# Memory keys and values between up-projection blocks, own-token projections beside the first norm

### Which function is being tuned?

```python
x = layer_norm(ALPHA * x + 0.5 * swiglu(x, ffn1_w_in, ffn1_w_down), ln1_g, ln1_b)      # D_FF = 2816
proj = x @ w_in            # c_q 384, c_kv 256, k_pe 32, fq fk fv 512 each, f_logit 8, mq 512, gates 3 x 1024
q = rope(rms_norm(c_q) @ w_uq); k, v = rms_norm(c_kv) @ w_ukv, rope(k_pe)
o_mla = causal_attention(q, k, v)                       # 8 heads
o_fox = causal_attention(fq, fk, fv, cumsum(log_sigmoid(f_logit + b_f)))   # 8 heads
mk, mv = split(mem @ mem_w_kv)                          # 256 memory tokens, 4 heads of 128
o_mem = softmax(mq @ mk.T * 128 ** -0.5) @ mv
g = sigmoid(gates + b_gate)
x = layer_norm(ALPHA * x + (g0 * (o_mla @ w_br_mla) + g1 * (o_fox @ w_br_fox) + g2 * (o_mem @ w_br_mem)) @ w_out,
               ln2_g, ln2_b)
x = layer_norm(ALPHA * x + 0.5 * swiglu(x, ffn2_w_in, ffn2_w_down), ln3_g, ln3_b)
```

### What was edited?

The memory keys and values are computed during the up projection: one `mk` block behind each of the up-projection steps 4 to 7, one `mv` block behind each of steps 8 to 11, in PSUM banks 4 to 7. The weight array keeps its order; a new list `FROM` gives the order of use. Behind the down projection TensorE now goes straight into `STEPS`, in which the latent query (`cq`), memory query (`mq`), first gate (`g0`) and forget-attention query (`fq`) projections stand first, with the turns of tiles 2 and 3 (`turn2`, `turn3`) among them. The gates that follow move up by one place each, and the first branch projection `br0` stands ahead of the last keys and the values (`fk2`, `fk3`, `fv_0` to `fv_3`). The first 15 own-token blocks have buffers that are free before the down projection ends. Buffer addresses, and the steps at which ScalarE and VectorE do their part of this, follow: the logarithm of the forget gates stands behind `ssk`, the split of the latent keys behind `uq`.

```diff
-STEPS = ["cq", "mq", "ckv0", "cqF", "ckv1", "ssq", "mqF", "kf", "ssk", "fq", "L0", "uq", "L1", "fqF", "g0_0",
-         "T0", "uqF", "V0", "T1", "g0_1", "V1", "uK0", "uK1", "uK2", "uK3", "uV0", "uV1", "uV2", "uV3",
-         "g1_0", "L2", "g1_1", "T2", "L3", "fk0", "V2", "T3", "L4", "g2_0", "V3", "T4", "L5", "fk1", "V4", "T5", "g2_1",
-         "V5", "fk2", "fk3", "fv_0", "L6", "fv_1", "T6", "L7", "fv_2", "L8", "T7", "fv_3", "L9", "V6", "T8", "br0",
-         "T9", "V7", "V8", "V9", "br1", "br2"]
+STEPS = ["cq", "mq", "turn2", "g0_0", "mqF", "turn3", "g0_1", "fq", "ckv0", "cqF", "ckv1", "ssq", "fqF", "kf", "ssk", "L0", "uq", "L1",
+         "g1_0", "T0", "uqF", "V0", "T1", "g1_1", "V1", "uK0", "uK1", "uK2", "uK3", "uV0", "uV1", "uV2", "uV3",
+         "L2", "g2_0", "T2", "L3", "fk0", "V2", "T3", "L4", "g2_1", "V3", "T4", "L5", "fk1", "V4", "T5", "br0",
+         "V5", "fk2", "fk3", "fv_0", "L6", "fv_1", "T6", "L7", "fv_2", "L8", "T7", "fv_3", "L9", "V6", "T8", "br1",
+         "T9", "V7", "V8", "V9", "br2"]
...
+MEM_AFTER = 4
+FROM, USED, USES = [], {}, {}
...
+for _f in range(NF):
+    use(f"up{_f}", [B["up1"] + 2 * _f, B["up1"] + 2 * _f + 1])
+    if MEM_AFTER <= _f < MEM_AFTER + 4:
+        use(f"mk{_f - MEM_AFTER}", [B["mk"] + _f - MEM_AFTER])
+    elif MEM_AFTER + 4 <= _f < MEM_AFTER + 8:
+        use(f"mv{_f - MEM_AFTER - 4}", [B["mv"] + _f - MEM_AFTER - 4])
...
-        V_FREE, A_FIRST, Q_FREE = B["cq"], B["cq"] + 10, B["cq"] + 16
-        E_FREE, A_FREE, X_FREE = B["uK0"] + 16, B["uK0"] + 34, B["fv_3"] + 24
+        K_FREE, V_FREE = USED["cq"] + 1, USED["cq"] + 15
+        A_FIRST, K_LAST = USED["cq"] + 24, USED["g1_0"]
+        E_FREE, A_FREE, X_FREE, P_FREE = USED["uK0"] + 24, USED["uK0"] + 34, USED["fv_3"] + 24, USED["a2"]
...
+            def memory_keys(j):
+                pe.wait_ge(mT_lo, 1)
+                if j >= 2:
+                    pe.wait_ge(mem_ev, j - 1)
+                feature_block(USED[f"mk{j}"], 4 + j % 2, (mThi, mTlo), M)
...
             for f in range(FIRST // 2, NF):
...
+                if MEM_AFTER <= f < MEM_AFTER + 4:
+                    memory_keys(f - MEM_AFTER)
+                elif MEM_AFTER + 4 <= f < MEM_AFTER + 8:
+                    memory_values(f - MEM_AFTER - 4)
...
-            pe.wait_ge(mT_lo, 1)
-            for j in range(4):
-                if j % 2 == 0:
-                    pe.wait_ge(t_lo, j // 2 + 1)
-                feature_block(B["mk"] + j, j, (mThi, mTlo), M)
-                if j == 1:
-                    turn_tile(2)
...
+                if st[:4] == "turn":
+                    turn_tile(int(st[4]))
+                elif st in ("cq", "mq", "fq"):
+                    own_chunks(uses_of(st), xq, QL if st == "cq" else NB, bank)
...
+                    if st == "ckv0":
+                        pe.wait_ge(t_lo, NT)
+                    feature_block(USED[st], bank, (x1hi, x1lo))
```

More of the change, by code:

```diff
@@ L98, in blocks_of, with use, uses_of @@
     return range(B[name], B[name] + COUNT[name])
+MEM_AFTER = 4
+FROM, USED, USES = [], {}, {}
+def use(name, blocks):
+    USED[name], USES[name] = len(FROM), len(blocks)
+    FROM.extend(blocks)
+for _f in range(NF):
[4 more added lines that the diff above has]
+        use(f"mv{_f - MEM_AFTER - 4}", [B["mv"] + _f - MEM_AFTER - 4])
+for _name, _count in BLOCK_ORDER:
+    if _name not in ("up1", "mk", "mv"):
+        use(_name, [B[_name] + _i for _i in range(_count)])
+def uses_of(name):
+    return range(USED[name], USED[name] + USES[name])
 def last_of(name):
-    return B[name] + COUNT[name] - 1
+    return USED[name] + USES[name] - 1
 WIDTH = {}
 for _name, _width in (("cq", 2 * QL), ("uq", HEADS * QK_MLA), ("a2", 2 * UP2_CHUNKS[2]), ("b2", 2 * UP2_CHUNKS[2])):
-    for _n in blocks_of(_name):
+    for _n in uses_of(_name):
         WIDTH[_n] = _width
-SPLIT = [n for name in B for n in blocks_of(name)
-         if name in ("up1", "dn1", "mk", "mv", "uK0", "kf") or name[:3] in ("ckv", "fv_") or name[:2] == "fk"]
+SPLIT = [n for name in USED for n in uses_of(name)
+         if name in ("dn1", "uK0", "kf") or name[:3] in ("ckv", "fv_") or name[:2] in ("up", "mk", "mv", "fk")]
 GROUPS = []
 for _s in STEPS:
-    if _s[0] in "LTV":
+    if _s[0] in "LTVt":
         continue
@@ L124 @@
 GROUPS += ["out"] + [f"{ab}{j}" for j in range(len(UP2_CHUNKS)) for ab in "ab"] + ["dn2"]
-BANK = {g: (i + 2) % 4 for i, g in enumerate(GROUPS)}
+BANK = {g: i % 4 for i, g in enumerate(GROUPS)}
 BY_VECTOR = {g for g in GROUPS if g in ("cqF", "fv3") or g[:2] in ("uV", "br") or g[0] in "gb"}
@@ L190, in layer_program @@
         xstage = at("xstage", [P, KD, S], F32, 32)
-        mThi = at("mThi", [P, KD, M], F32R, 32)
-        mTlo = at("mTlo", [P, KD, M], F32R, 40)
+        mThi = at("mThi", [P, KD, M], F32R, 56)
+        mTlo = at("mTlo", [P, KD, M], F32R, 64)
         Kfox = at("Kfox", [P, HEADS, S], F32, 32)
@@ L204, in layer_program @@
         res = at("res", [P, 2, D], F32, 96)
-        memstage = at("memstage", [P, KD, M], F32, 96)
-        lng = at("lng", [P, D], F32, 104)
-        lnb = at("lnb", [P, D], F32, 108)
+        memstage = at("memstage", [P, KD, M], F32, 48)
+        lng = at("lng", [P, D], F32, 32)
+        lnb = at("lnb", [P, D], F32, 36)
         merged = at("merged", [P, NB], F32, 82)
@@ L211, in layer_program @@
         gates = at("gates", [P, 3, NB], F32, 108)
-        mk = at("mk", [P, MEM_HEADS, M], F32, 114)
-        mv = at("mv", [P, 2, 512], F32, 118)
+        mk = at("mk", [P, MEM_HEADS, M], F32, 140)
+        mv = at("mv", [P, 2, 512], F32, 144)
         Vfox = at("Vfox", [P, NT, S], F32, 122)
@@ L232, in layer_program @@
         rinv = at("rinv", [P, 2], F32, 138 + (CONSTS + 48) / 256)
-        prob = at("prob", [P, 2, S], F32, 140)
-        probT = at("probT", [P, 2, S], F32, 144)
+        prob = at("prob", [P, 2, S], F32, 114)
+        probT = at("probT", [P, 2, S], F32, 118)
         Qmem = at("Qmem", [P, MEM_HEADS, OWN], F32, 148)
@@ L241, in layer_program @@
         seen = at("seen", [P, S], F32, 155)
-        angle = at("angle", [P, S], F32, 140)
-        turns = at("turns", [P, S], F32, 142)
-        pos = at("pos", [P, S], I32, 144)
+        angle = at("angle", [P, S], F32, 157)
+        turns = at("turns", [P, S], F32, 112)
+        pos = at("pos", [P, S], I32, 114)
         kf = at("kpe_and_forget", [P, S], F32, 159)
@@ L282, in layer_program @@
         raw_at |= {f"x{i}": 48 + 4 * i for i in range(8)} | {f"a{i}": 84 + 4 * i for i in range(6)}
-        raw_at |= {f"m{i}": 114 + 4 * i for i in range(2)} | {f"v{i}": 122 + 4 * i for i in range(2)}
+        raw_at |= {f"m{i}": 140 + 4 * i for i in range(2)} | {f"p{i}": 114 + 4 * i for i in range(2)}
+        raw_at |= {f"k{i}": 40 + 4 * i for i in range(2)} | {"v0": 122, "u0": 128}
         RAW = {k: at(f"raw_{k}", [P, 1024], F32, o) for k, o in raw_at.items()}
@@ L299, in raw_places @@
             places = named("s", 6) + named("r", 4)
-            if n < B["cq"] or n >= E_FREE:
+            if n < USED["cq"] or n >= E_FREE:
                 places += named("e", 6)
-            if n >= E_FREE:
-                places += named("m", 2)
[L304 to L308, removed]
+            elif n < USED["ckv0"]:
+                places += named("e", 4)
+            if K_FREE <= n < K_LAST:
+                places += named("k", 2)
+            if USED["cq"] <= n < USED["fv_0"]:
+                places += named("u", 1)
+            if V_FREE <= n < USED["fv_0"]:
+                places += named("v", 1)
+            if n >= V_FREE:
+                places += named("q", 2)
+            if E_FREE <= n < USED["a0"]:
+                places += named("m", 2)
+            if n >= P_FREE:
+                places += named("p", 2)
+            if USED["cq"] <= n < USED["uK0"]:
+                places += ["a5"]
+            if A_FIRST <= n < USED["uK0"]:
+                places += named("a", 5)
+            if n >= A_FREE:
                 places += named("a", 6)
@@ L325, in layer_program @@
         raw_place, raw_before, raw_lap = {}, {}, {}
-        for n in range(BLOCKS):
+        for n in range(len(FROM)):
             raw_place[n], raw_before[n] = oldest(raw_places(n), raw_place,
-                                                 lambda c: again.get(c[0], 0) if n >= B["uK0"] else 0)
+                                                 lambda c: again.get(c[0], 0) if n >= USED["uK0"] else 0)
             raw_lap[n] = sum(raw_place[m] == raw_place[n] for m in range(FIRST, n + 1))
@@ L334, in layer_program @@
             else:
-                hi_place[n], hi_before[n] = oldest(range(4 if n < B["cq"] else 2), hi_place, lambda c: 0)
+                hi_place[n], hi_before[n] = oldest(range(4 if n < USED["cq"] else 2), hi_place, lambda c: 0)
         ps = ctx.enter_context(nc.psum_tensor("ps", [P, 8, NB], F32))
@@ L347, in layer_program @@
         ln1_in, ln2_in, ln3_in = sem("ln1_in"), sem("ln2_in"), sem("ln3_in")
```

(148 more changed lines are left out.)

47 lines of the change are left out of this document (9 added, 38 removed).

### What does the profiler show before the change?

How to read it: one execution, slowest core, us unless ns; L and a number is a source line. 1 busy time by engine, 2 the same in 40 slices (tenths; PEclk the granted TensorE clock), 3 DMA queues, 4 the chain that set the end, 5 groups by cost and what they waited for, 6 DMA issues and landing times.

```text
span 633.5 us, 8116 instructions; the slowest of 8 cores (626.6 to 633.5 us)
## 1 busy us (share of the span) xinstructions
PE 611.2 (96%) x2933; PEld 442.1 (70%) x2933; DVE 153.6 (24%) x226; ACT 182.5 (29%) x272; POOL 179.9 (28%) x94
## 2 busy tenths in 40 slices
PE   8999999999999999999999989999999999799974
PEld 6888888888888888888888879675656774333411
DVE  4200000410000003113111584136733243200001
ACT  5422222223222224224222153235453233010010
POOL 0354444343444444444444187000200000100000
PEclk9999999999999999999999999999999999989998
DMA  8994223232222324933320055999899998999993
GB/s 246 294 325 134 100 100 100 99 94 90 88 97 99 100 99 136 294 136 100 98 70 0 2 135 148 299 332 282 246 300 339 316 332 231 320 323 325 327 332 107
DMA packets 38069, 120.28 MB, mean 190 GB/s; under 512 B 5008, under 2 KB 8224, under 8 KB 38032
## 3 DMA queue, kind: packets, MB, share of 16 engines
q1 hardware_dynamic: 36432, 116.73, 57.7%
q0 software_dynamic: 944, 2.40, 1.7%
q10 hardware_dynamic: 656, 0.66, 0.3%
HBM read 118.96 MB, written 0.26 MB: 188 GB/s over the span
## 4 chain that ended last, share of the span: by engine, by line
PE 90%; DMA 4%; DVE 3%; issue 1%; ACT 1%; SPq 1%; POOL 0%; DVEq 0%; ACTq 0%; POOLq 0%
PE ps L1080 45%; PE ps L1135 18%; PE ps L1098 13%; PE ps L1283 4%; DMA raw_e<-weights 3%; PE ps L1185 2%; PE ps L1108 2%; PE ps L1311 1%; PE ps L1260 1%; PE ps L1268 1%; PE ps L1321 1%; PE ps L1142 1%; DMA xstage<-xT 1%; PE ps L1352 1%; SPq L457 1%
## 5 line engine op out<-in xcount | busy, mean ns | idle before, releaser
L1080 PE MATMUL ps<-xhi,whi 128*128 128x512 f32 x352 | 137.9, 392 | 1.3 <-DVE wlo_s L802 1.2
L1080 PE MATMUL ps<-xlo,whi 128*128 128x512 f32 x352 | 137.5, 391 | 0.0
L496 POOL TENSOR_TENSOR wlo_s<-raw_s,whi 128x1024 fp32r<-128x1024 f32 x26 | 63.1, 2431 | 99.2 <-ACT whi L535 99.0
L496 POOL TENSOR_TENSOR wlo_e<-raw_e,whi 128x1024 fp32r<-128x1024 f32 x24 | 57.4, 2393 | 73.1 <-ACT whi L535 73.1
L1080 PEld LDWEIGHTS ps<-xhi,whi 128*128 128x128 f32 x352 | 66.4, 189 | 16.4 <-issue 2.8
L1080 PEld LDWEIGHTS ps<-xlo,whi 128*128 128x128 f32 x352 | 66.5, 189 | 13.6
L849 DVE SCALAR_TENSOR_TENSOR h<-silu,ps 128x512 f32<-128x512 f32 x22 | 15.1, 688 | 198.3 <-PE ps L1080 188.7
L496 POOL TENSOR_TENSOR wlo_r<-raw_r,whi 128x1024 fp32r<-128x1024 f32 x20 | 49.0, 2453 | 48.3 <-ACT whi L535 48.3
L1080 PE MATMUL ps<-xhi,wlo_s 128*128 128x512 f32 x144 | 56.5, 392 | 0.0
L1135 PE MATMUL ps<-whi,hhi 128*128 128x512 f32 x176 | 54.4, 391 | 0.3 <-POOL wlo_s L496 0.3
L1135 PE MATMUL ps<-whi,hlo 128*128 128x512 f32 x176 | 54.2, 389 | 0.0
(11 more groups left out here) (292 smaller groups left out, 832.0 us busy)
## 6 DMA issues: line engine op xcount, KB each, us to landing
raw_s<-weights SPq DMA_DIRECT2D x60, 512.0 KB, 10.1
raw_r<-weights SPq DMA_DIRECT2D x40, 512.0 KB, 8.3
raw_e<-weights SPq DMA_DIRECT2D x38, 512.0 KB, 8.4
raw_a<-weights SPq DMA_DIRECT2D x23, 512.0 KB, 18.5
raw_q<-weights SPq DMA_DIRECT2D x11, 512.0 KB, 15.0
raw_x<-weights SPq DMA_DIRECT2D x8, 512.0 KB, 9.0
raw_x<-weights SPq DMA_DIRECT2D x8, 384.0 KB, 17.4
raw_m<-weights SPq DMA_DIRECT2D x5, 512.0 KB, 12.9
```

What stands on the lines that cost most here:

```text
L496: nc.gpsimd.tensor_tensor(parts_of(n)[1][:], RAW[raw_place[n]][:], parts_of(n)[0][:].bitcast(F32), ALU.subtract).then_inc(w_lo_pool, 1)
L1080: ins = mm(ps[:, bank, 0:width], weights_of(w, P)[:, k, :], xp[:, k, :], start=k == 0 and i == 0, stop=k == KD - 1 and i == 2)
```

### How long did it take before?

| | |
|---|---|
| time, median of 3 runs | 636.66 us (636.39 to 638.04) |
| the profiled execution's own time | 635.74 us |
| its span on the slowest core (core 3; the 8 cores 626.6 to 633.5) | 633.5 us |
| TensorE busy | 611.2 us, 96% |
| TensorE weight loads busy | 442.1 us, 70% |
| VectorE, ScalarE, GpSimd busy | 153.6, 182.5, 179.9 us |
| moved by DMA | 120.28 MB, mean 190 GB/s |

### What did the forecast say?

TensorE, busy in nearly all of the span, was taken to set the pace; only idle or slowed time could be won. Gains of 3.6 + 3.1 = 6.7 us, less 0.7 us, gave 6 us: 630.7 us, range 624.5 to 636.

### Did it help?

New time over old: 0.9966, so close to no change.

The changed kernel takes 634.76 us (median of 20 runs, 633.33 to 637.07) where the kernel before takes 637.1 us, also the median of 20 runs. The ratio is 0.9966, 95% interval 0.9958 to 0.9974: 2.2 us faster, a little over a third of the 6 us that were forecast. Two slow runs of the kernel before (663.96 and 724.50 us) are left out of the ratio, which is why the two medians differ by a little more. The time lies inside the range; the size of the gain does not fit the sum.

What follows compares the result with a forecast made beforehand.

Steps and rivals of the forecast that it cites:

- The work itself would not change: Whole kernel: the memory projections are the same matmuls before and after, so moving them saves none of their own time.
- 3.6 us at the first norm: First norm: TensorE's 2.15 us wait for the third tile and about 1.5 us of slower clock both go.
- About 3 us at the end, from four branch blocks loaded ahead of the values: Kernel end: 2 MB less to load, 6.5 us, against 3.4 us of moved TensorE work; about 3 of 5.7 us waits go.
- the early blocks do not carry their lead to the end: 520 to 540 us: DMA share 0.84, queue short of free buffers, so the 15 early blocks' lead is mostly absorbed there.
- 0.7 us for new waits in the middle: First softmax: no longer covered by the forget-branch query projection; perhaps 0.7 us lost to new short waits.
- The feared other side: Latent key norm and first two softmaxes uncovered, 6.8 us for two projections; end keeps its waits; about 640 us; slower 0.08.

### Why was the prediction right in direction and wrong in size?

The main cause of the small gain: the order of steps took the forget-query projection away from beside the first softmax, and TensorE then waited there and, on half of the cores, ran slower behind the wait. With that one projection and its fold put back to where they had stood around the first scores, everything else as changed, the kernel took 631.23 us instead of 634.76, a ratio to the kernel before of 0.9914 (0.9898 to 0.9930) instead of 0.9966 (0.9958 to 0.9974). That is 3.3 us, more than the 2.2 us that the change kept.

- **The work itself would not change: right.** TensorE is busy 611.4 us after and 611.2 us before, with 2,933 matmul records each.
- **3.6 us at the first norm: right on core 3, from which it was read.** The 2.15 us wait for the third tile is gone, and the clock there is 1.00 where it was 0.85. Only three of the eight cores had that lower clock before, so the mean of the cores is about 2.15 + 3/8 x 1.5 = 2.7 us. The forecast gave two reasons, more loaded work beside the norm and no more weight splits on GpSimd. By the trace it is mostly the second: TensorE comes to the third tile 6.1 us after the end of the down projection, hardly later than before (5.7 us), but the tile is ready after 4.4 us instead of 7.7. No run separates the two. The order also needs the early loads: with all but two of the 15 blocks held back until the down projection was done, the kernel took 657.59 us.
- **About 3 us at the end, from four branch blocks loaded ahead of the values: right in kind and nearly in size.** The waits for weights at the end fell by 3.6 us on core 3 and by 3.6 - 1.3 = 2.3 us in the mean of the cores. The time from the first matmul of the second up projection to the last matmul fell by more, 3.9 us in the mean; the other 1.6 us were not traced. With the branch projection alone put back behind the values the kernel took 641.85 us, and the mean wait for weights at the end was 4.7 us against 1.3 with the change; part of those 7 us is a new wait in the middle, which the branch projection had covered. That the early blocks do not carry their lead to the end fits this: with them in place and the branch put back, the waits returned. SyncE, which issues the loads, did run out of free buffers on the way: its waits for TensorE at 520 to 540 us add up to 12.4 us (9.6 before).
- **0.7 us for new waits in the middle: this is the step that failed.** The place was named, but its price was a guess. It is 3.6 us on core 3 and 3.2 us in the mean of the cores: from the first scores to the second values core 3 took 15.68 us, where 12.90 us with a fold of about 0.8 us inside it had been enough (the fold rearranges the projected query). The price of the wait can be read from the trace before, in the lines below. The projection of the position keys and forget logits (`kf`), behind which the chain of ScalarE and VectorE starts, ends at 424.2 us, and the probabilities are ready at 433.0 us, 8.8 us later, a 3.35 us reciprocal among it. TensorE came for them at 435.7 us, so 2.7 us of slack was there. The change took 3.5 us of query projection and about 0.8 us of its fold out of that time: 4.3 - 2.7 = 1.6 us of wait, and 1.75 us was measured. The rest of the loss is a second wait of 0.59 us (0.29 before), for the copy out of PSUM, and on four cores the slower clock behind the waits.
- **Not in the sum: two more waits, about 1.2 us.** The next softmax is waited for 0.6 us longer than before, and the last branch projection, which now follows the last values directly, waits 0.6 us for its input.
- **The sum with the measured terms**, means of the eight cores of one execution each: 2.7 + 3.9 - 3.2 - 1.2 = 2.2 us. From the first matmul to the last the mean fell by 2.1 us, from 617.6 to 615.5, and the kernel became 2.2 us faster. That the two gains were forecast at 3.6 + 3.1 = 6.7 us and measured at 2.7 + 3.9 = 6.6 is partly luck: each was off by 0.8 or 0.9 us, in opposite directions.
- **The feared other side, two uncovered projections at 6.8 us and an end that keeps its waits, came true by half.** One projection's place cost 3.6 us on core 3, and the end did not keep its waits: what the projection put back won in the middle arrived at the end in full.

The lines of the kernel before from which the price of the wait could be read, TensorE and then VectorE:

```profile
423.79 0.39 PE L1080 MATMUL ps<-x1hi,wlo_a 128*128 128x512 f32 x1
...
424.97 3.65 PE L1108 MATMUL ps<-raw_a,own_tokens_turned 128*64 128x512 f32 x16
```

```profile
432.67 0.35 DVE L1010 TENSOR_SCALAR prob<-prob,rinv 128x256 f32<-128x256 f32 x1
```

One attempt shows that the hole is not filled by work from its own stretch. With half of a gate projection moved ahead of the first turn, and the loads in the same order, the kernel took 634.61 us: the wait at the first turn became a wait of 1.86 us at the second values, whose copy stood behind 1.99 us of weight splits on ScalarE. The clock then stayed up in that stretch, but what this won was lost again behind it, with 2.2 us of waits for weights at the end in the mean of the cores instead of 1.3; why these grew is open.

### What carries over to other kernels?

When a projection is moved to fill one hole, look at what it was covering where it stood: take the other engines' chain beside it, from the matmul that starts it to the result that TensorE comes back for, and compare it with the TensorE work that is left there. If that is shorter, the difference is the new wait: 1.6 us by this reckoning here, 1.75 us measured. A slower clock behind it can cost as much again, here 1.6 to 3.0 us on four of eight cores and nothing on the others, so read more cores than one. Here a projection from outside the stretch filled the hole, and one moved inside the stretch only moved it.

### What did the runs show of the hardware that was not expected?

VectorE operations were stretched while GpSimd worked beside them. The third tile's norm before the change, on VectorE, and GpSimd in the same time:

```profile
372.95 2.69 DVE L878 SCALAR_TENSOR_TENSOR res<-res,moments,lng 128x1024 f32<-128x1024 f32 x1
375.74 3.21 DVE L880 SCALAR_TENSOR_TENSOR X<-res,moments,lnb 128x1024 f32<-128x1024 f32 x1
```

```profile
369.79 8.09 POOL L496 TENSOR_TENSOR wlo_s<-raw_s,whi 128x1024 fp32r<-128x1024 f32 x3
```

The same two operations in the changed kernel, with GpSimd idle:

```profile
396.54 1.27 DVE L911 SCALAR_TENSOR_TENSOR res<-res,moments,lng 128x1024 f32<-128x1024 f32 x1
397.91 1.28 DVE L913 SCALAR_TENSOR_TENSOR X<-res,moments,lnb 128x1024 f32<-128x1024 f32 x1
```

2.69 and 3.21 us against 1.27 and 1.28: 3.35 us in all, more than the whole 2.15 us that TensorE waited for this tile. The operation that reads one operand from PSUM (`res<-X,ps`) took 1.21 to 1.22 us in both. The Trainium skill, page "SBUF — State Buffer", section "SBUF: two separate sides", says that a VectorE operation with two SBUF inputs and a GpSimd operation that reads SBUF hold a shared port pair in turn, the later one fully blocked. The trace agrees: both sides are longer there, the VectorE operations of 1.3 us by 1.4 and 1.9 us, and the GpSimd operations, which take 2.4 us undisturbed, by up to 1 us.
